# Five projection panels split over the contraction beside the modulation's second half, the state space without pauses, and other banks for the convolution

## The edit

- Panels `u` 0 and 1 and `ga` 0 to 2 are split: five new panels `part` of four units multiply blocks 0 to 7 of `h` with the first half of their weight rows, ScalarE copies the sums to SBUF (`half_sum`), and later panels of four units multiply blocks 8 to 15; VectorE adds the two halves (`both_halves`).
- 16 of the 20 half units are taken in between the modulation's units from its 37th on, instead of five from the 46th; 19 weight units instead of eight are loaded before the modulation ends.
- The first half of the first norm is done in one piece instead of five, and the second half one tick behind the closing of its sums, at tick 17.
- The state space has one phase in every tick from tick 23, instead of a pause after every seventh phase from tick 11. Its matrices move in SBUF.
- The four convolution panels of the second block use four pairs of banks instead of two.
- TensorE's exchange of halves for the rotary embedding comes one tick later, and the two 64-row halves of a head pair are issued in turn.

```diff
@@ -23,18 +23,17 @@
-ADAP = ((8, 0), (78, 16), (185, 96), (207, 96), (300, 128))
+ADAP = ((20, 0), (78, 16), (185, 96), (207, 96), (300, 128))
 LAG = 2
-EARLY = {43: (0,), 47: (1,), 51: (2,), 55: (3,), 59: (4,), 63: (5, 6, 7)}
-TAKEN = {46: 0, 50: 1, 54: 2, 58: 3, 62: 4}
-NEARLY = 8
+NEARLY = 19
+TAKEN = {37 + n * 26 // 15: n for n in range(16)}
+EARLY = {a - 3: (n,) for a, n in TAKEN.items()} | {61 + n: (16 + n,) for n in range(3)}
 NWIDE = 56
 NXN = 16
-SSM0 = 11
-STRIDE = 7
+SSM0 = 23
 MAGIC = 12582912.0
...
@@ -152,7 +151,7 @@
-    return SSM0 + p + p // STRIDE
+    return SSM0 + p
...
@@ -266,9 +265,12 @@
     u_even, u_odd = (u3.rearrange("p f (c e) -> p f e c", e=2)[:, :, e, :] for e in range(2))
-    xh_ = [RF[:, 8192 + 1024 * i:9216 + 1024 * i] for i in range(4)]
-    lb2 = RF[:, 12288:14336].rearrange("p (c f s) -> p c f s", c=2, f=8)
-    ct2 = RF[:, 14336:16384].rearrange("p (c f s) -> p c f s", c=2, f=8)
+    X2 = 21504
+    lb2 = fv(X2, 2048).rearrange("p (c f s) -> p c f s", c=2, f=8)
+    ct2_ = [fv(X2 + 2048, 1024), RF[:, 15360:16384]]
+    ct2 = [x.rearrange("p (f s) -> p f s", f=8) for x in ct2_]
+    xh_ = [RF[:, 10240:11264], RF[:, 11264:12288], *ct2_]
+    half_sum = lambda i: RF[:, 8192 + 1024 * i:9216 + 1024 * i] if i < 2 else RF[:, 10240 + 1024 * i:11264 + 1024 * i]
     pairs_bu = lambda i: PS[:, 4 + i % 2, :].rearrange("p (e c n) -> p e c n", e=2, c=2)
...
@@ -318,9 +320,9 @@
     v_once = Points(sem("v_once"), "ones", "eps", "eps2", "cact", "ldt", "mag_arg", "angle", "turn", "turn2", "f", "f2",
-                    "bias", "gfp", "rstd1", "ct2", "A2", "rstd2", "angle2", "rope", "lam", "spc", "ss2", "rstd3", "r1", "y", "rstd4",
+                    "bias", "gfp", "rstd1", "ct2", "ga0", "ga1", "ga2", "A2", "rstd2", "angle2", "rope", "lam", "spc", "ss2", "rstd3", "r1", "y", "rstd4",
                     "rs4", "ms", "msr", "rstdf")
-    a_once = Points(sem("a_once"), "th", "cols", "dt", "mag", "sin", "std1", "b", "std2", "sin2", "lam", "std3", "std3b",
+    a_once = Points(sem("a_once"), "th", "cols", "dt", "mag", "sin", "std1", "b", "part0", "part1", "part2", "part3", "part4", "std2", "sin2", "lam", "std3", "std3b",
                     "std4", "stdf")
...
@@ -379,17 +381,17 @@
     w_in, w_in2 = w2("w_in"), w2("w_in_2")
-    by_h = lambda k: (h_ready, k + 1)
+    by_h, by_h_b = (lambda k: (h_ready, k + 1)), (lambda k: (h_ready, k + 9))
+
+    for i in range(5):
+        panel("part", i, w_in, 0, 8, i * 512 if i < 2 else 4096 + (i - 2) * 512, h, by_h, a_once.at("part%d" % i))
     for i in range(2):
-        panel("u", i, w_in, 0, 16, i * 512, h, by_h, (evac_a["u"], i + 1))
-
-    turns = [0, 1, 2, 3, 8, 9, 10, 11, 4, 5, 6, 7, 12, 13, 14, 15]
-    unit_src, panel_of = [unit_src[n] for n in turns], [panel_of[n] for n in turns]
-    for x in panels:
-        x.ids = [n for n in range(16) if panel_of[n] is x]
-    for name, c0 in (("ga", 4096), ("gb", 6144)):
-        for i in range(4):
-            panel(name, i, w_in, 0, 16, c0 + i * 512, h, by_h, (evac_a[name], i + 1))
+        panel("u", i, w_in, 8, 8, i * 512, h_b, by_h_b, (evac_v["u"], i + 1))
+    for i in range(3):
+        panel("ga", i, w_in, 8, 8, 4096 + i * 512, h_b, by_h_b, v_once.at("ga%d" % i))
+    panel("ga", 3, w_in, 0, 16, 4096 + 1536, h, by_h, (evac_a["ga"], 4))
+    for i in range(4):
+        panel("gb", i, w_in, 0, 16, 6144 + i * 512, h, by_h, (evac_a["gb"], i + 1))
     for i in range(2):
...
@@ -449,7 +451,7 @@
             x.bank = 4 * (x.i % 2)
-        elif x.name == "o" or x.name == "ff2" and x.i < 12:
+        elif x.name in ("o", "conv") or x.name == "ff2" and x.i < 12:
             x.bank = 2 * (x.i % 4)
...
@@ -510,22 +512,24 @@
         if n < 0:
-            return [at_ada[n + NADA]] + [at_unit[i] for i in EARLY.get(n + NADA, ())[:2]]
+            return [at_ada[n + NADA]] + [at_unit[i] for i in EARLY.get(n + NADA, ())]
         if n < len(TAKEN):
             return []
-        if n == len(TAKEN):
-            return range(at_unit[NEARLY - 2] + 1, at_unit[n + LOOK] + 1)
-        first = at_unit[min(n - 1 + LOOK, NW - 1)] + 1
+        first = max(NSTART, at_unit[min(n - 1 + LOOK, NW - 1)] + 1)
         return range(first, at_unit[min(n + LOOK, NW - 1)] + 1)
-    close_tick = [-32, -1] + [n for n, bank in closes]
+    close_tick = [-32, len(TAKEN)] + [n for n, bank in closes]
     assert all(acc_tick[16 * g + 15] < close_tick[g] for g in range(2, 10))
     row_bank, row_close_bank = (0, 7), (2, 5)
-    norm_bank, rstd1 = (1, 5), PS[:, 4, T:2 * T]
+    rstd1 = PS[:, 4, T:2 * T]
+
+    def norm_tile(k):
+        return PS[:, ((2, 3, 5) if k < 8 else (5, 6, 7))[k % 8 % 3], 0:T]
+
...
@@ -585,14 +589,14 @@
     X_TURN, COLUMNS, X_SUMS = -NADA + 6, -NADA + 10, -NADA + 12
-    B_TURN, MATRICES, MATRICES_C = -NADA + 24, -NADA + 39, len(TAKEN) + 2
-    ROW_CLOSE, NORM1 = [-32, -1], [-31, len(TAKEN)]
+    B_TURN, MATRICES, MATRICES_C = -NADA + 24, -NADA + 40, len(TAKEN) + 4
+    ROW_CLOSE, NORM1 = [-32, len(TAKEN)], [-31, len(TAKEN) + 1]
-        free = {b: (h_ready, 8) if b < 4 else None for b in range(8)}
+        free = {b: (h_ready, 8) if b in (2, 3) else None for b in range(8)}
...
@@ -886,11 +890,13 @@
             pe.wait_ge(q_v, 16)
+            hs = [slice(64 * x, 64 * x + 64) for x in range(2)]
             for x in range(2):
-                hs = slice(64 * x, 64 * x + 64)
                 wait_bank(ba[x])
-                pe.matmul(PS[:, ba[x], 0:256], F[hs, qt + 128:qt + 256], F[hs, KK + kv * T:KK + kv * T + T], start=True, stop=True)
-                t = pe.matmul(PS[:, ba[x], 256:384], F[hs, qt:qt + 128], F[hs, KK + kv * T:KK + kv * T + 128], start=True, stop=True)
+            for x in range(2):
+                pe.matmul(PS[:, ba[x], 0:256], F[hs[x], qt + 128:qt + 256], F[hs[x], KK + kv * T:KK + kv * T + T], start=True, stop=True)
+            for x in range(2):
+                t = pe.matmul(PS[:, ba[x], 256:384], F[hs[x], qt:qt + 128], F[hs[x], KK + kv * T:KK + kv * T + 128], start=True, stop=True)
             t.then_inc(s2_done, 1)
...
@@ -1037,6 +1042,8 @@
                 b_turn()
+            if n == NORM1[0]:
+                free[5] = h_ready, 8
             if n == MATRICES:
...
@@ -1061,7 +1068,7 @@
             for i in range(4):
-                if n == end_of["Q", i]:
+                if n == end_of["Q", i] + 1:
                     new.append(swap_halves(i, 4, fv(Q2 + 1024 * i, 1024)))
...
@@ -1266,14 +1273,15 @@
                 yield
-            yield
-            yield
+            for i in range(4):
+                yield
             bc = lambda x: x.unsqueeze(2).broadcast_to([P, 32, 32])
             c0, c1 = (by_t(fv(CT + 1024 * ci, 1024)) for ci in range(2))
-            n0, n1 = (by_t(RF[:, 14336 + 1024 * ci:15360 + 1024 * ci]) for ci in range(2))
-            t0, t1 = by_t(xh_[2]), by_t(xh_[3])
+            n0, n1 = (by_t(x) for x in ct2_)
+            t0, t1 = by_t(xh_[0]), by_t(xh_[1])
             v.wait_ge(m_copied, 12)
+            v.wait_ge(m_turned, 13)
             v.tensor_tensor(t0, c1, bc(ai), ALU.mult)
...
@@ -1290,13 +1298,14 @@
             s8 = slice(8 * q, 8 * q + 8)
-            tile = lambda k: PS[:, norm_bank[q] + k % 8 % 3, 0:T]
+            tile = norm_tile
             v.wait_ge(modacc, q + 1)
             v.wait_ge(*v_once.at("rstd1"))
+            v.wait_ge(*a_once.at("b"))
             for n in range(10):
...
@@ -1308,7 +1317,7 @@
                     v.scalar_tensor_tensor(tile(k), X3[:, k, :], A1[:, k:k + 1], rstd1, ALU.mult, ALU.mult).then_inc(n1_scaled, 1)
-                if q == 0 and n % 2:
+                if n == 9:
                     yield
...
@@ -1427,9 +1436,27 @@
+        def both_halves(x):
+            i = x.i
+            v.wait_ge(*passed(x.name, i))
+            if x.name == "u":
+                if i == 0:
+                    v.wait_ge(acc_turned, 2)
+                v.wait_ge(*a_once.at("part%d" % i))
+                v.tensor_tensor(fv(U + 1024 * i, 1024), banks(x), half_sum(i), ALU.add).then_inc(evac_v["u"], 1)
+            else:
+                if i == 0:
+                    v.wait_ge(h_ready, 16)
+                    v.wait_ge(x_saved, 16)
+                v.wait_ge(*a_once.at("part%d" % (2 + i)))
+                v.tensor_tensor(fv(GA + 1024 * i, 1024), banks(x), half_sum(2 + i), ALU.add).then_inc(v_once.sem, 1)
+            yield
+
         def gate1(x, off, done):
             v.wait_ge(*passed(x.name, x.i))
+            if x.name == "ps":
+                v.wait_ge(evac_a["ga"], x.i + 1)
             v.scalar_tensor_tensor(g, g, 1.0, banks(x), ALU.add, ALU.mult).then_inc(done, 1)
...
@@ -1959,6 +1987,8 @@
             i = x.i
+            if x.name == "u" or x.name == "ga" and i < 3:
+                return [both_halves(x)]
             if x.name == "glu":
...
@@ -2455,7 +2484,7 @@
                 bias_save()
-            if n == 12:
+            if n == NEARLY + 1:
                 x_save()
...
@@ -2527,16 +2556,22 @@
```

(44 more changed lines are left out.)

## What the kernel has to compute

```python
c_act = jax.nn.silu(c)
mod = c_act @ w_ada[l] + b_ada[l]                     # 2048 -> 6 * 2048
sh1, sc1, g1, sh2, sc2, g2 = ...jnp.split(mod, N_MOD, axis=-1)
h = rms_norm(x, norm_mix_g[l]) * (1.0 + sc1) + sh1
proj = h @ w_in[l]                                    # 2048 -> 8192
u, q, k, v, ga, gb = jnp.split(proj, split_at, axis=-1)
y_ssm = s5_branch(u, ...)                             # 64 groups of 16 channels, 64 states
...
merged = sigmoid(ga) * (y_ssm @ w_proj_ssm) + sigmoid(gb) * (y_att @ w_proj_attn)
...
# second block
xr = causal_depthwise_conv(xr, conv_w, conv_b)        # xr from h @ w_in, width 4
q, k = rope(q, positions), rope(k, positions)
y_att = sliding_window_sink_attention(q, k, v, sinks)
```

## Baseline

| what | value |
|---|---|
| median of three runs | 3131.34 us |
| the profiled execution's own time | 3131.46 us |
| its span | 3130.1 us |
| mean granted clock of TensorE | 0.985 |
| TensorE busy | 3028.0 us, 97% |
| VectorE busy | 2055.1 us, 66% |
| ScalarE busy | 1387.6 us, 44% |
| moved by DMA | 632.05 MB, mean 202 GB/s; in the first two slices of 78 us 347 and 238 GB/s |

### One profiled run, no edit

The page is one execution under the profiler, slowest core; times in us unless marked ns, Lnnn a source line. Parts: engine busy times, 40 slices in busy tenths (PEclk is TensorE's granted clock), DMA queues, the critical chain, the costliest instruction groups (busy, mean ns, idle before and its releaser), DMA issues.

```text
span 3130.1 us, 48444 instructions
## 1 busy us (share of the span) xinstructions
PE 3028.0 (97%) x20187; PEld 2738.3 (87%) x20187; DVE 2055.1 (66%) x2367; ACT 1387.6 (44%) x1697; POOL 236.3 (8%) x253
## 2 busy tenths in 40 slices
PE   6799999899999999999999999999999999999998
PEld 2699999899888888889998999999898888888887
DVE  6777777688676755556786776666556745555555
ACT  2333334433443444444555654554445544444443
POOL 6643330000000000000000000000000000000000
PEclk8899999999999999999999999999999999999999
DMA  9765578788577766564554555445555656565664
GB/s 347 238 206 176 173 229 286 249 299 300 176 257 252 253 202 189 194 188 155 191 166 149 175 175 159 151 147 172 181 195 164 193 189 188 195 184 197 186 194 154
DMA packets 303512, 632.05 MB, mean 202 GB/s; under 512 B 21856, under 2 KB 26352, under 8 KB 302720
## 3 DMA queue, kind: packets, MB, share of 16 engines
q1 hardware_dynamic: 298496, 618.74, 60.8%
q0 software_dynamic: 2000, 4.88, 0.5%
q10 hardware_dynamic: 2800, 5.33, 0.5%
HBM read 624.66 MB, written 4.21 MB: 201 GB/s over the span
## 4 chain that ended last, share of the span: by engine, by line
PE 87%; DVE 6%; DMA 4%; ACT 2%; issue 2%; SPq 0%; ACTq 0%; DVEq 0%
PE PS L1007 18%; PE PS L994 12%; PE PS L995 11%; PE PS L996 11%; PE PS L1011 10%; PE PS L1023 7%; PE PS L1024 6%; PE PS L1025 6%; DVE wlo L1911 1%; ACT whi L2444 1%; DMA F<-in_w_ada 1%; DMA raw<-in_w_in 1%; DVE aacc L1900 1%; PE PS L770 1%; DVE F L1645 1%
## 5 line engine op out<-in xcount | busy, mean ns | idle before, releaser
L1911 DVE TENSOR_TENSOR wlo<-raw,whi 128x1024 fp32r<-128x1024 f32 x869 | 1089.3, 1260 | 806.5 <-ACT whi L2444 805.6
L2444 ACT ACTIVATE whi<-raw 128x1024 fp32r<-128x1024 f32 x869 | 916.7, 1059 | 1135.0 <-PE PS L996 432.6
L994 PE MATMUL PS<-R,whi 128*128 128x256 f32 x3584 | 1032.3, 288 | 23.0 <-DVE wlo L1911 10.8
L995 PE MATMUL PS<-R,whi 128*128 128x256 f32 x3584 | 1020.0, 285 | 0.0
L996 PE MATMUL PS<-R,wlo 128*128 128x256 f32 x3584 | 1019.7, 285 | 0.0
L994 PEld LDWEIGHTS PS<-R,whi 128*128 128x128 f32 x3584 | 694.0, 194 | 38.0 <-DVE wlo L1911 14.7
L995 PEld LDWEIGHTS PS<-R,whi 128*128 128x128 f32 x3584 | 694.4, 194 | 0.6 <-issue 0.5
L996 PEld LDWEIGHTS PS<-R,wlo 128*128 128x128 f32 x3584 | 693.7, 194 | 0.0
L1007 PE MATMUL PS<-R,whi 128*128 128x512 f32 x2496 | 627.9, 394 | 10.8 <-DVE R L1821 5.4
L1007 PEld LDWEIGHTS PS<-R,whi 128*128 128x128 f32 x2496 | 451.3, 190 | 92.7 <-issue 11.5
L1011 PEld LDWEIGHTS PS<-R,wlo 128*128 128x128 f32 x2496 | 341.2, 191 | 24.4
(11 more groups left out here) (406 smaller groups left out, 1856.6 us busy)
## 6 DMA issues: line engine op xcount, KB each, us to landing
raw<-in_w_in SPq DMA_DIRECT2D x285, 512.0 KB, 4.1
raw<-in_w_ff SPq DMA_DIRECT2D x176, 512.0 KB, 4.2
raw<-in_w_ada SPq DMA_DIRECT2D x145, 512.0 KB, 5.0
raw<-in_w_mlp_up SPq DMA_DIRECT2D x128, 512.0 KB, 3.9
raw<-in_w_mlp_down SPq DMA_DIRECT2D x128, 512.0 KB, 4.0
F<-in_w_ff SPq DMA_DIRECT2D x80, 512.0 KB, 4.4
raw<-in_w_out SPq DMA_DIRECT2D x53, 512.0 KB, 4.5
F<-in_w_ada SPq DMA_DIRECT2D x47, 512.0 KB, 6.0
```

The source lines that it names most:

```text
L994: pe.matmul(o, whi[:, s, c:c + P], x.operand.hi(k), start=first, stop=False, skip_group_check=True)
L995: pe.matmul(o, whi[:, s, c:c + P], x.operand.lo(k), start=False, stop=False, skip_group_check=True)
L1911: v.tensor_tensor(wlo[:, i % SPN, :], words(j), whi[:, i % SPN, :].bitcast(F32), ALU.subtract).then_inc(lo_done, 1)
L2444: a.activation(whi[:, i % SPN, :], words(j), ACT.Copy).then_inc(hi_done, 1)
```

## On the chip

Change in run time: -0.56%.

| | before | after |
|---|---|---|
| median (four runs each) | 3132.34 us | 3115.18 us |
| lowest to highest | 3129.93 to 3135.30 us | 3112.20 to 3117.74 us |
| ratio after to before, 95% interval | | 0.9944 [0.9927, 0.9962] |
| the profiled execution's own time; its span | 3131.46; 3130.1 us | 3117.74; 3116.4 us |
| mean granted clock of TensorE | 0.985 | 0.986 |

A forecast was written before the change was run, and what follows sets the result against it. The prediction took TensorE to bound the kernel, busy 97% of the span except at the start. Gains of 22 + 3 + 3 + 1 = 29 us gave 3102 us, between 3086 and 3121 us.

The forecast's parts named there:

- the start: First 160 us: 16 half units woven beside the modulation's second half; twentieth unit ends near 158 us, not 180: 22 us gained.
- conv's banks: Second block's convolution: third panel waits 6.2 us for the first one's bank; 3 us counted, as norm blocks come late too.
- the rotary exchange: TensorE's exchange of halves waits 5.3 us in five places; one tick later takes about 3 us of it.
- interleaved halves: A head pair's two 64-row halves issued in turn: perhaps 1 us saved.
- state space without pauses: State-space stage: the same work in fewer ticks, so nothing gained.
- The rival: State-space stage: VectorE late, TensorE waits 0.6 us in each of 64 ticks, 38 us; about 3140 us; slower: 0.07.

## Review

### Why the time fell inside the range, and which terms of the sum were wrong

The kernel became faster by 17.5 us (3132.34 to 3115.18 us, ratio 0.9944), where the forecast summed 29 us: 22 us from the start, 3 us from conv's banks, 3 us from the rotary exchange and 1 us from interleaved halves, and nothing from the state space. The time is inside the range of 3086 to 3121 us. That it came out inside is partly luck: the largest term was far too large and the one for the convolution's banks far too small. In what follows, "lead" is how much earlier than in the kernel before a weight unit's last high x high matmul starts, in one trace each. The main cause of the measured gain is the four pairs of banks for the second block's convolution panels, which brought 8.5 us: in all five traces with them the lead rises by that much within one weight unit. With the second block's parts alone (banks, rotary exchange, interleaved halves) the kernel took 3119.37 us, 11.3 us less than before, and with the first block's part alone (the start and the state space without pauses) 3124.86 us, 7.8 us less.

- **The start, 22 us: the step that failed.** The mechanism works. Forecast was that 16 half-row units run beside the modulation's second half; 114 matmuls of their kind ran by 140 us, not 50. The modulation's last row matmuls moved from 124 to 144.4 us (142 forecast), as transfers of 6.4 to 8.5 us stand in the chain there. The twentieth unit ended at 165.3 us, where 158 was forecast; 2.4 of these 7.3 us came with the modulation's end, and in 140 to 160 us the clock was 0.83, 6.8 us at half clock. Before, it ended at 190.3 us, 182.7 us without the 7.6 us of state-space work in it (units 11 to 19 took 33.5 us there, nine units alone 9 x 2.88 = 25.9 us; 180 forecast). That is a lead of 17.4 us, of which 7.8 us reached the end, so the term measured 7.8 us and not 22. What failed is the step from "TensorE bounds the kernel" to taking the lead at unit 20 as a lead at the last unit.
- **Where that lead went.** After, 4.7 us of it are left at unit 104, when the state space is done. 6.7 us went at unit 24: TensorE waits 3.26 us for the sum of the two halves of panel `u` 0, which now ends in the tick in which the state space starts, and then runs 6.8 us at 1.2 GHz, worth 3.4 us. With the state space one tick later both were gone and the kernel took 3107.57 us, ratio 0.9922. The Trainium skill, TensorE: Matmul & The Clock Gate, section HAM oscillation — how this bites in real kernels, says of a loop that waits for transfers between its groups of matmuls that the clock is throttled in such a wait and the next group starts cold. Here the wait is for a sum of VectorE's, and the traces agree: three kernels with the panel's sum in the same tick waited 3.1 to 3.8 us and ran at half clock from 182 or 183 us (for 6.8 us in two, for 3.4 us with the first block's part alone), and two with a tick between had no half clock there. Another 6.8 us at half clock, from 418 us, took 3.4 us; nothing stands idle ahead of that one. It begins where 16 one-column matmuls of a closing sum follow directly on the narrow matmuls of the state space; this order stands in three traces, all with half clock there, and the seven other such closings between 320 and 430 us, with full-width matmuls in between, had none. No run changed the order alone, so this cause is likely and not shown.
- **The stage behind the state space.** The forecast's sum counted neither transfers nor VectorE behind 160 us. There the next groups of the modulation are loaded beside the units: at 440 to 480 us TensorE is busy for 35.42 of 40 us while DMA is busy 0.86 of the time, and transfers of weights hold 32.5% of the chain of waits in 404 to 480 us. With the third group spread to unit 60 instead of 78, DMA in 200 to 420 us went from 0.58 to 0.67, TensorE there stayed at 220.00 of 220 us, and the kernel took 3097.84 us, ratio 0.9893: 16 us less than with the change as it stands (0.51% by the ratios). So time that TensorE gains at the start is partly paid back in a stage that it does not bound, and that stage could have been eased. Whether transfers or VectorE's sums set its pace was not separated, as the edit moves both. With this edit and the state space one tick later together the kernel took 3097.97 us, no less than with this edit alone: the wait and half clock at unit 24 were gone too, but the 6.9 us that the tick gives by itself did not come on top, so how far the two losses are one stays open.
- **Conv's banks, 3 us: under-sized.** They brought 8.5 us, all within one unit, number 489. The wait of 6.2 us went whole, where the forecast let half of it stay for late blocks of the norm; no wait for those came. With it went 6.8 us at half clock, which began 2.2 us before the wait ended, so that 4.6 us of work ran at half clock and cost 2.3 us: 6.2 + 2.3 = 8.5 us. The forecast left the clock out, though 0.83 in 1640 to 1660 us stood in the trace.
- **Rotary exchange and interleaved halves, 3 + 1 us.** 2.6 us, by the lead from unit 490 (10.7) to the end (13.3) with the second block's parts alone, and 1.5 us in the trace after. The exchange's waits fell from 5.3 to 0.7 us, more than the 3 us forecast, while waits for low parts in 1560 to 1900 us rose from 4.9 to 6.4 us (7.3 after). The two terms were not taken apart.
- **State space without pauses, nothing.** With that alone the kernel took 3128.42 us, ratio 0.9989: 3.4 us faster, with an interval that reaches from 0.6 to 6.3 us. The stage then ends ahead of the denser transfers, which may be the reason; that is not shown. In the change the stage starts twelve ticks later, so it does not end earlier.
- **The rival, VectorE late in the denser state space.** It did not come: no wait for low parts in 200 to 420 us, with VectorE busy for 178.87 and, with the modulation's third group spread to unit 60, for 199.84 of 220 us.

### What to carry to other kernels

An idle stretch that is filled at the start is worth what of it survives the stages behind; follow the lead unit by unit and look for the first tick in which a consumer now stands beside its producer, and for stages in which transfers or another engine pace the units. A wait of a few microseconds on TensorE can cost a third of its length or more again in half clock behind it (2.3 us for 6.2, 3.4 us for 3.3): read the granted clock of the window behind a wait before sizing it. Where one stage leaves DMA and VectorE room and the next does not, loads that may be made in either belong in the first. Gains of two such repairs need not add up: measure them together.

### What the runs showed of the hardware that was not expected

At the 6.2 us wait of the convolution panels (before) and at the 3.26 us wait at the state space's start (after) the granted clock was at half for 6.8 us each (0.83 in a window of 20 us). The first stretch began 2.2 us before its wait ended and the second as its wait ended, so these waits cost 8.5 and 6.7 us. A wait of 1.2 us at the state space's start left the clock full (1.00 in 160 to 180 us, before), and so did one of 2.7 us with the state space a tick later and the modulation's third group spread to unit 60 (1.00 in 160 to 180 and in 180 to 200 us).

A half-clock stretch of the same length came at 418 us with TensorE busy for 20.00 of 20 us, in a window where the kernel before stayed at full clock:

```profile
410.00:430.00 20.00, 20.00 (x150) 19.21 (x149) 12.93 (x20) 4.52 (x5) 5.69 (x4) 0.83 0.54 158
```

```profile
410.00:430.00 20.00, 20.00 (x175) 19.21 (x174) 11.90 (x21) 7.23 (x9) 6.71 (x5) 1.00 0.53 156
```

The first line is after, the second before: 150 matmuls instead of 175 in the same busy time. It begins inside 16 matmuls of one column each (L705, the closing of a sum of the modulation) that follow directly on the narrow matmuls of the state space (L774, L775):

```profile
416.55 0.38 PE L775 MATMUL PS<-F 32*128 32x128 f32 x2
416.86 2.54 PE L705 MATMUL PS<-ones,aacc 128*128 128x1 f32 x16
419.26 0.56 PE L999 MATMUL PS<-R,whi 128*128 128x256 f32 x1
```

In two more traces the two kinds of narrow work meet like this, and both have about 3.4 us at half clock that begins within 1.5 us of the last of the 16, with no wait ahead: with the first block's part alone (clock 0.91 in 410 to 430 us) and with the state space a tick later and the third group spread to unit 60 (0.91 in 320 to 340 us). The other seven such closings between 320 and 430 us of the eight traces have a unit of full-width matmuls or more between the state space's matmuls and the 16, and the clock stayed full. So a TensorE that counts as busy can still lose its clock. No run changed this order alone, so it is a cause that fits all ten places and not one that was tested.
